# A convolution block's GLU and depthwise steps: two buffers for gate and input tiles, and a stage boundary between the two

**Profile.** The page is one execution under the profiler, slowest core; times in us unless marked ns, Lnnn a source line. Parts: engine busy times, 40 slices in busy tenths (PEclk is TensorE's granted clock), DMA queues, the critical chain, the costliest instruction groups (busy, mean ns, idle before and its releaser), DMA issues.

```text
span 3865.9 us, 72066 instructions; the slowest of 8 cores (3846.8 to 3865.9 us)
## 1 busy us (share of the span) xinstructions
PE 2685.4 (69%) x24516; PEld 1598.7 (41%) x24848; DVE 2063.9 (53%) x2771; ACT 2205.8 (57%) x4172; POOL 566.6 (15%) x1376
## 2 busy tenths in 40 slices
PE   4455666616666654677777787778877659899998
PEld 2222333304555551232342342424433239566666
DVE  0233555522222226899988999989888841111110
ACT  3334444445565645677778788777877642233332
POOL 0132444412121210000000000000000003122222
PEclk9787889857778777899999999999999865899999
DMA  6333222210101001121241332414423257111110
GB/s 208 119 133 113 90 97 99 77 42 23 34 24 32 27 9 43 58 78 57 90 126 38 111 99 71 144 49 148 128 87 118 83 164 276 39 42 42 42 35 25
DMA packets 94887, 321.12 MB, mean 83 GB/s; under 512 B 11328, under 2 KB 23744, under 8 KB 91456
## 3 DMA queue, kind: packets, MB, share of 16 engines
q1 hardware_dynamic: 94528, 316.48, 25.3%
HBM read 282.76 MB, written 33.69 MB: 82 GB/s over the span
## 4 chain that ended last, share of the span: by engine, by line
PE 43%; DVE 22%; ACT 14%; issue 11%; DMA 6%; POOL 3%; DVEq 1%; SPq 0%; ACTq 0%; POOLq 0%
DVE junk L817 13%; PE pb L453 7%; PE pb L1108 6%; PE pb L801 4%; PE pb L1085 4%; PE pb L659 4%; PE pb L1000 3%; ACT rl L799 2%; PE pb L911 2%; PE pb L786 2%; PE pb L882 2%; PE pb L640 2%; PE pb L887 2%; DMA wadefer<-w_ada 2%; PE pb L1052 1%
## 5 line engine op out<-in xcount | busy, mean ns | idle before, releaser
L817 DVE TENSOR_SCALAR_CACHE_REDUCE junk<-score,bis 128x512 uint8<-128x512 f32 (+15 forms) x224 | 1063.1, 4746 | 28.3 <-DVE bis L825 1.3
L900 ACT ACTIVATE Ex<-pb 128x512 bf16<-128x512 f32 x1088 | 588.7, 595 | 126.1 <-PE pb L911 83.6
L799 ACT ACTIVATE rl<-pb 128x512 bf16<-128x512 f32 x1088 | 563.2, 602 | 111.0 <-PE pb L787 96.3
L801 PE MATMUL pb<-rl,dgw 128*128 128x512 bf16 x1046 | 403.2, 403 | 171.9 <-ACT rl L799 141.8
L453 PE MATMUL pb<-Wp,xT 128*128 128x512 bf16 (+2 forms) x1861 | 369.2, 354 | 73.0 <-DVE xT L407 65.0
L911 PE MATMUL pb<-V,Ex 128*128 128x65 bf16 x4352 | 279.5, 196 | 107.5 <-DVE dgw L769 54.7
L911 PEld LDWEIGHTS pb<-V,Ex 128*128 128x128 bf16 x4352 | 229.0, 99 | 288.7 <-issue 215.0
L1094 ACT ACTIVATE rr<-pb,b1c 128x128 f32<-128x128 f32 x512 | 145.9, 367 | 334.0 <-PE pb L1085 332.1
L786 PE MATMUL pb<-IKT,iqT 64*128 64x512 bf16 x544 | 223.2, 416 | 89.6 <-DMA iqT<-iqT_scr 77.7
L801 PEld LDWEIGHTS pb<-rl,dgw 128*128 128x128 bf16 x1088 | 101.8, 97 | 434.4 <-issue 434.2
L453 PEld LDWEIGHTS pb<-Wp,xT 128*128 128x128 bf16 x1920 | 164.8, 107 | 239.4 <-issue 132.8
(11 more groups left out here) (197 smaller groups left out, 4302.9 us busy)
## 6 DMA issues: line engine op xcount, KB each, us to landing
V<-V_scr SPq DMA_DIRECT2D x136, 520.0 KB, 4.7
KT<-KT_scr SPq DMA_DIRECT2D x136, 512.0 KB, 4.1
xt<-xb SPq DMA_DIRECT2D x64, 512.0 KB, 4.4
stg<-w_ff SPq DMA_DIRECT2D x32, 1024.0 KB, 7.2
wadefer<-w_ada SPq DMA_DIRECT2D x4, 4096.0 KB, 16.1
xt<-xo SPq DMA_DIRECT2D x32, 512.0 KB, 4.3
stw<-w_in SPq DMA_DIRECT2D x8, 1572.0 KB, 7.9
V_scr<-Vg SPq DMA_DIRECT2D x16, 520.0 KB, 2.9
```

Of the source, the lines that this page charges most:

```text
L799: S.op("act", lambda a: a.activation(out=r_t[:], in_=PB[zb][:, :], func=AF.Relu), reads=[bPB[zb]], writes=[b_r])
L801: S.op("pe", lambda t: t.matmul(PB[sb_][:, :], lhsT=dgw[:, h, :], rhs=r_t[:], start=(h == 0), stop=(h == 7)), reads=[b_dgw, b_r], writes=[ ...
L817: S.op("dve", lambda v: v.tensor_scalar(out=junk8[:, 0:nk], in0=sc_t[:, 0:nk], scalar1=bs[:, 0:1], scalar2=0.0, op0=OP.is_ge, op1=OP.add, ...
L900: S.op("act", lambda a: a.activation(out=e_t[:], in_=PB[pl][:, :], func=AF.Exp, scale=0.125), reads=[bPB[pl]], writes=[b_e])
```

**Old kernel.**

- time, median of 2 runs: 3878.68 us (3875.13 to 3882.22)
- the profiled execution: 3867.4 us, span 3865.9 us
- TensorE busy, whole span: 2685.4 us (69%)
- ScalarE busy, whole span: 2205.8 us (57%)
- VectorE busy, whole span: 2063.9 us (53%)
- depthwise matmuls, line 659: 1984, 148.1 us busy, 82.6 us idle before them

**Reference program.**

```python
u  = rms_norm(x, g_norm1) * (1 + sc1) + sh1
q, k, v, iq, ik, iw, ca, cg = split(u @ w_in)      # BATCH 2, SEQ 8192, D_MODEL 1024
# ... sparse attention on q, k, v, iq, ik, iw
def conformer_conv(a, g, w_dw, b_dw, ln_g, ln_b):  # a, g: (B, S, 512)
    u = a * sigmoid(g)                             # the GLU
    y = causal_depthwise_conv(u, w_dw) + b_dw      # 31 taps per channel
    return silu(layer_norm(y, ln_g, ln_b))
```

**Patch.** The gate tile `sg` and the GLU output `uT` get two buffers each, `sg` by channel chunk and `uT` by slot. A new `S.mark()` stands between the last GLU operation and the first depthwise one, so that a slot has six segments instead of five, and in a step the depthwise part of slot n is emitted in turns with the GLU part of slot n+1. The PSUM banks stay as they were, bank 4 and bank 5, under other names. No arithmetic changes.

```diff
-                    sg, b_sg = sbt(p2, "sg", [128, 160], F32)
-                    uT, b_uT = sbt(p2, "uT", [128, 4, 160], BF16)
+                    sgs = [sbt(p2, "sg%d" % i, [128, 160], F32) for i in range(2)]
+                    uTs = [sbt(p2, "uT%d" % i, [128, 4, 160], BF16) for i in range(2)]
...
+                        uT, b_uT = uTs[n % 2]
...
                             def conv_in(cc):
+                                pbi = 4
+                                sg_t, b_sg_t = sgs[cc % 2]
...
-                                S.op("act", lambda a: a.activation(out=sg[:], in_=PB[4][:, 160:320], func=AF.Sigmoid,
+                                S.op("act", lambda a: a.activation(out=sg_t[:], in_=PB[pbi][:, 160:320], func=AF.Sigmoid,
                                                                    bias=bias_cc[:, 4 + cc:5 + cc]),
-                                     reads=[bPB[4], b_biascc], writes=[b_sg])
...
+                                     reads=[bPB[pbi], b_biascc], writes=[b_sg_t])
...
                         S.op("dve", lambda v: v.tensor_scalar(out=uT[:, :, 0:32], in0=uT[:, :, 0:32], scalar1=hfl_sb[:, n:n + 1],
                                                               scalar2=None, op0=OP.mult), reads=[b_uT, b_hfl], writes=[b_uT])
+                        S.mark()
                         for cc_ in range(4):
                             def conv_dw(cc):
+                                pbo = (PB[5], bPB[5])
+
                                 def mcv(t):
                                     last = None
                                     for j in range(31):
-                                        last = t.matmul(PB[5][:, 0:128], lhsT=dgc[:, cc, j, :], rhs=uT[:, cc, 2 + j:2 + j + 128],
+                                        last = t.matmul(pbo[0][:, 0:128], lhsT=dgc[:, cc, j, :], rhs=uT[:, cc, 2 + j:2 + j + 128],
                                                         start=(j == 0), stop=(j == 30))
```

More of the change, by code:

```diff
@@ L639, in mmc @@
                                         for kc in range(8):
-                                            last = t.matmul(PB[4][:, half * 160:(half + 1) * 160],
+                                            last = t.matmul(PB[pbi][:, half * 160:(half + 1) * 160],
                                                             lhsT=Wp[:, kc, c0 + cc * 128:c0 + (cc + 1) * 128], rhs=xT_t[:, kc, :],
@@ L643, in mmc @@
                                     return last
-                                S.op("pe", mmc, reads=[b_xT, b_Wp], writes=[bPB[4]])
-                                S.op("act", lambda a: a.activation(out=sg[:], in_=PB[4][:, 160:320], func=AF.Sigmoid,
+                                S.op("pe", mmc, reads=[b_xT, b_Wp], writes=[bPB[pbi]])
+                                S.op("act", lambda a: a.activation(out=sg_t[:], in_=PB[pbi][:, 160:320], func=AF.Sigmoid,
                                                                    bias=bias_cc[:, 4 + cc:5 + cc]),
-                                     reads=[bPB[4], b_biascc], writes=[b_sg])
-                                S.op("dve", lambda v: v.scalar_tensor_tensor(out=uT[:, cc, :], in0=PB[4][:, 0:160], scalar=bias_cc[:, cc:cc + 1],
-                                                                             in1=sg[:], op0=OP.add, op1=OP.mult),
-                                     reads=[bPB[4], b_biascc, b_sg], writes=[b_uT])
+                                     reads=[bPB[pbi], b_biascc], writes=[b_sg_t])
+                                S.op("dve", lambda v: v.scalar_tensor_tensor(out=uT[:, cc, :], in0=PB[pbi][:, 0:160], scalar=bias_cc[:, cc:cc + 1],
+                                                                             in1=sg_t[:], op0=OP.add, op1=OP.mult),
+                                     reads=[bPB[pbi], b_biascc, b_sg_t], writes=[b_uT])
                             conv_in(cc_)
@@ L658, in mcv @@
                                     for j in range(31):
-                                        last = t.matmul(PB[5][:, 0:128], lhsT=dgc[:, cc, j, :], rhs=uT[:, cc, 2 + j:2 + j + 128],
+                                        last = t.matmul(pbo[0][:, 0:128], lhsT=dgc[:, cc, j, :], rhs=uT[:, cc, 2 + j:2 + j + 128],
                                                         start=(j == 0), stop=(j == 30))
                                     return last
-                                S.op("pe", mcv, reads=[b_uT, b_dgc, b_dgc2], writes=[bPB[5]])
-                                S.op("act", lambda a: a.activation(out=yT[:, cc, :], in_=PB[5][:, 0:128], func=AF.Identity,
+                                S.op("pe", mcv, reads=[b_uT, b_dgc, b_dgc2], writes=[pbo[1]])
+                                S.op("act", lambda a: a.activation(out=yT[:, cc, :], in_=pbo[0][:, 0:128], func=AF.Identity,
                                                                    bias=bdw_sb[:, cc:cc + 1]),
-                                     reads=[bPB[5], b_bdw], writes=[b_yT])
+                                     reads=[pbo[1], b_bdw], writes=[b_yT])
                             conv_dw(cc_)
```

**Forecast.** Phase 2 was taken as a chain bound by order, not one engine; a step falling from 35.5 to about 30.5 us saves 75 us over 15 steps, so 3878.7 - 75 gives about 3804 us, range 3755 to 3840.

**Outcome.** New time over old: 0.9751, so faster.

| | before | after |
|---|---|---|
| time, median | 3883.65 us (10 runs) | 3788.18 us (11 runs) |
| ratio, 95% interval | | 0.9751 (0.9725 to 0.9778) |
| the profiled execution | 3867.4 us, span 3865.9 us | 3794.37 us, span 3792.7 us |
| phase 2, mean of eight cores | 694.8 us | 598.7 us |
| first to last halo mask, mean of eight cores | 533.4 us | 430.2 us |

The account below looks back on a forecast made before the run.

Parts of the forecast that it names:

- Phase 2 is bound by order and not by one engine: Phase 2: a step takes 35.5 us as a chain, with TensorE busy 63% and ScalarE 57% of it.
- the boundary counts and the second gate buffer does little: Phase 2: depthwise chunks falling between the next slot's GLU chunks count; the second gate buffer alone does little, bank 4 staying single.
- ScalarE's share up to the mask: One step of phase 2: sigmoids with table loads, norms and copies run about 18 us from 1284.75, TensorE mostly idle.
- The block of about 13 us: Depthwise chunks in each phase 2 step: this block leaves the chain, and a step goes from 35.5 to about 30.5 us.
- The terms of the sum: Per step of phase 2: roughly 13 us leaves; 1.5 us of copies, about 4 us of chunks and some 2 us of tail come back.
- The first two chunks stand ahead of the second GLU matmuls: On TensorE in each step: the second GLU matmuls come about 4 us later behind two depthwise chunks.
- four copies: Copies behind the depthwise chunks join ScalarE's sequence in each step, 4 x 0.37 = 1.5 us.
- The tail of a step: Scaling and transposes that hid beside the depthwise block come out, adding some 2 us a step.
- The added stage: End of phase 2: it costs little, since the last depthwise part runs beside a layer norm; no size given.
- The rival forecast: Waits at the four copies, bank 5 delaying GLU matmuls some 5 us a step, low clock: about 3880 us; within 2%, chance 0.49.

**Why the prediction was right, and which terms were mis-sized.**

The cause is the place of the depthwise chunks. In the kernel before, a slot's four depthwise chunks of 31 matmuls ran behind its own GLU, one after the other with a copy by ScalarE after each. In one such block of 12.73 us ScalarE worked for 4.05 us; in the 18.97 us of sigmoids, norms and table loads up to the next mask TensorE worked for 7.77 us. The new stage boundary lets the chunks of one slot be emitted between the GLU chunks of the next. A steady step fell from 36.86 to 29.71 us, and phase 2 from 694.8 to 598.7 us (means of eight cores). These 96.1 us are all of the 97 us that the ratio of 0.9751 stands for.

That it is this and not the buffers is shown by what was taken away. With the second buffers alone the phase took 694.3 us: nothing. With buffers and boundary, but the chunks emitted behind the GLU of the next slot instead of within it, it took 680.4 us: 14.4 of 96.1 us. With one depthwise tap of 31, which leaves out nearly all of the depthwise matmuls, the phase fell by 75.5 us in the kernel before and by 19.9 us in the changed one: by this difference, 55.6 us of what these matmuls cost are now hidden. The other 40.5 us (619.3 to 578.8 us, both with one tap) come from what else stood in series in the block: with one tap it took 6.52 us from the mask to the projections in the kernel before, where the matmuls and copies follow one another at about 0.93 us a link, and 2.86 us in the changed kernel. The split is rough. With one tap the projections ran at a lower clock (5.14 us a step against 3.40 in the kernel before, 5.42 against 5.03 in the changed one), which gives back part of what leaving the matmuls out saved, most of it in the kernel before, so 55.6 us is rather too low.

The rival was TensorE's clock, since the granted clock in these steps rose from 0.77 to 0.89. It is not what the gain rests on: with one tap the clock was 0.68 in the changed kernel and 0.67 in the kernel before, and between these two the boundary still saved 40.5 us; and with one tap the changed kernel's phase was 19.9 us shorter at 0.68 than with all taps at 0.89. From the first GLU matmul to the mask the kernel before needed 20.34 us with all taps and 20.32 us with one, at clocks of 0.77 and 0.67: that stretch goes by ScalarE, apart from short waits for TensorE. For the rest of the gain no pair of kernels at equal clock was run. The rows give an idea of the clock's part: the four chunks took 9.5 us a step in the kernel before, the first one 3.47 us, and 7.6 us in the changed kernel, and one wait of 0.66 us for GLU matmuls at 2.29 us went; against this the projections grew by some 1.5 us. Worked out from these numbers, as an estimate, it is about 1 us of the 7.15 us a step.

Point by point, with what was forecast first:

- Phase 2 is bound by order and not by one engine; the boundary counts and the second gate buffer does little. This held, for both second buffers together. One reading was off: ScalarE's share up to the mask is 19.0 us in the step read (1284.75 to 1303.72), not 18.
- The block of about 13 us leaves the chain, and a step goes from 35.5 to about 30.5 us. The direction held. The terms of the sum (13 less 1.5, 4 and 2) give 5.5 us a step and not the 5 that was used. Measured over the same 15 steps it was 6.9 us (35.6 to 28.7); in steady steps, without the shorter last three, 7.15.
- The first two chunks stand ahead of the second GLU matmuls, which costs about 4 us, and four copies add 1.5 us. The 4 us is the term that was mis-sized. The stretch from first GLU matmul to mask grew by 1.30 us, not 5.5. TensorE had stood idle for 2.52 us ahead of the second GLU matmuls, until the results of the first were read out of the single bank 4, and the two chunks now run in that time: the second GLU matmuls began 1.57 us later (5.36 us after the first ones, against 3.79). Nor was it these that the sigmoid waited for. Its table load came 1.45 us later mostly because two copies of 0.37 us and a wait of 0.65 us for the second chunk stand ahead of it on ScalarE. Over the whole stretch the four copies came to about 1.5 us, as forecast; the wait of 0.65 us was made up for by the wait of 0.66 us for the third GLU matmuls, which went.
- The tail of a step comes out, some 2 us. In one step it was 2.85 us from the mask to the projections. The projections grew as well, which had no term in the sum: 16 matmuls over the 512 columns took 5.03 us a step instead of 3.40 (15 recorded). So the stretch from the mask to the next GLU matmul fell by 8.45 us, not by 11.
- The added stage costs little. It cost 7.1 us behind the last mask.
- The rival forecast: TensorE and ScalarE wait for one another at each copy, and nothing is gained. This did not come about: ScalarE's idle time ahead of the depthwise copies was 0.35 us a copy, where it had been 1.9.

The mechanism was right, but that the number came so near is in part luck, as two errors went opposite ways: the GLU stretch was forecast to grow by 4.2 us a step more than it did, and the rest to shrink by 2.55 us more than it did. That left 97 us where 75 had been worked out, and the time near the middle of the range.

**What to carry to other kernels.**

Where two engines take turns in long blocks within one step, cutting the step so that one engine's block falls between the other's pieces is worth more than buffers; the buffers only make it allowed. Price such a change by the chain of the engine that sets the pace: what is put in on the other engine counts only beyond the time that it stands idle at that place anyway (here 2.52 us of the two chunks' 3.8), and what is put in on the pacing engine (here the four copies, about 1.5 us) counts as it stands. The block's handoffs leave the chain together with its work: with one matmul a chunk the boundary still saved 40.5 us. An added pipeline stage has to be paid once, at the end.

**What the hardware showed that I had not expected.**

A busier TensorE ran its projections slower. In the kernel before, the projections follow the depthwise block and the transposes directly, and 15 recorded matmuls of 16 over 512 columns took 3.40 us. In the changed kernel TensorE stood idle for 6.07 us until the halo's norm came, and 16 such matmuls behind it took 5.93 us; with the boundary kept, but three of the four chunks directly ahead of them again, they took 3.62 us. The mean granted clock of the steps rose from 0.77 to 0.89 all the same. In one such step (core 7) the clock dropped to its lower level (1.2 GHz of 2.4) while the engine was idle: the granted clock was 1.00 from 1176 to 1182 us, 0.50 from 1183 to 1189 and 1.00 again from 1190, and the last matmul ahead of the gap had ended at 1177.05. The Trainium skill, "TensorE: Matmul & The Clock Gate", Part 1, describes such a gate between half and full rate that goes by how busy the engine has lately been; the trace agrees, with these clocks and durations. Whether the step would get shorter with that idle time filled was not tried.

ScalarE's table loads took 1.28 us each, and the sigmoid behind one began within 0.02 us of its end (load from 1161.41, sigmoid at 1162.70). The Trainium skill, "ScalarE: Activation LUTs", section "What ACT_TABLE_LOAD costs", gives about 1283 ns for the load, with which the trace agrees, and some 1380 ns of drain besides, which no gap around the loads in these steps shows; here the measurement decides.
